# Zeros on TensorE until the input arrives, and a reordered start of a streaming encoder step on eight cores

### What is the reference?

```python
def half_swiglu(x, norm_g, w_in, w_out):
    h = rmsnorm(x, norm_g)
    gate, up = jnp.split(h @ w_in, 2, axis=-1)
    return x + 0.5 * ((jax.nn.silu(gate) * up) @ w_out)

def macaron_layer(x, ffn1, mix, ffn2, state_gla=None, cache_k=None, cache_v=None):
    x = half_swiglu(x, *ffn1)
    x, s_gla, k_keep, v_keep = token_mixing(x, *mix, state_gla=state_gla, cache_k=cache_k, cache_v=cache_v)
    x = half_swiglu(x, *ffn2)
    return x, s_gla, k_keep, v_keep
```

### What does the change do?

Seven plain f32 matmuls of a tile of zeros (`fs`, filled by DVE) go ahead of the first blocks on PE, into the norm's bank. ACT, not DVE, writes the high parts of x at the start, each followed by its own semaphore step; DVE writes only the low parts. PE multiplies the high parts of x first and each low part two k later. ACT splits four units, not three, before the list, and squares x only after that; it loads the set of tables that holds Ln and Exp first of all. The first norm stands behind unit 2 on PE, no longer behind units 0 and 1. The table's load moves behind the high parts on ACT's queue; the state's load moves to the start of the mixing stage, among the small loads there and ahead of the cached keys, with a semaphore of its own for which PE waits at its use (`OX`).

```diff
+FIRST, WARM = 4, 7
-def at_step(far):
-    found, done = [], far(0) - 1
+def at_step(far, first):
+    found, done = [], first - 1
...
-SPLITS_AT = at_step(ahead)
-LOWS_AT = at_step(lambda u: AHEAD_DVE)
+SPLITS_AT = at_step(ahead, FIRST)
+LOWS_AT = at_step(lambda u: AHEAD_DVE, AHEAD_DVE)
...
             def first_blocks():
+                pe.wait_ge(s_warm, 1)
+                for i in range(WARM):
+                    mm(norm_bank[:, :], fs[:, 0:P], fs[:, :])
+                def lows_of_x(k):
+                    pe.wait_ge(s_h, k + 1)
+                    for u in range(2):
+                        mm(banks[u][:, :], parts(u)[0][:, k * P:(k + 1) * P], hL[:, k], start=False, stop=False)
                 for k in range(KD):
-                    pe.wait_ge(s_h, k + 1)
+                    pe.wait_ge(s_high, k + 1)
                     for u in range(2):
                         if k == 0:
                             pe.wait_ge(s_wH, SPLIT_RANK[u])
-                        high = parts(u)[0][:, k * P:(k + 1) * P]
-                        mm(banks[u][:, :], high, hH[:, k], start=(k == 0), stop=False)
-                        mm(banks[u][:, :], high, hL[:, k], start=False, stop=False)
+                        mm(banks[u][:, :], parts(u)[0][:, k * P:(k + 1) * P], hH[:, k], start=(k == 0), stop=False)
+                    if k >= 2:
+                        lows_of_x(k - 2)
+                for k in (KD - 2, KD - 1):
+                    lows_of_x(k)
...
-                pe.wait_ge(s_const, 32)
-                norm(0)
...
+                    if name == (1, 0):
+                        pe.wait_ge(s_const, 16)
+                        norm(0)
...
+                    pe.wait_ge(s_state, 16)
                     v = gvo[0:NO, name * GDV:(name + 1) * GDV]
...
+            act.preload_act_table_set("natural_log_exp_and_others")
             split(0)
-            split(1)
-            act.dma_start(tab[:, :], table).then_inc(s_const, 16)
-            act.dma_start(state_s[:, :, :], state_in).then_inc(s_const, 16)
+            act.wait_ge(s_vec, 16)
             for k in range(KD):
                 act.wait_ge(s_x[k // 2], 16)
+                act.activation(hH[:, k], xT[:, k], ACT.Copy, scale=vec[:, G_FFN1 + k:G_FFN1 + k + 1]
+                               ).then_inc(s_high, 1)
+                if k == 0:
+                    split(1)
+            act.dma_start(tab[:, :], table).then_inc(s_const, 16)
+            for u in range(2, FIRST):
+                split(u)
+            for k in range(KD):
                 square(0, k)
-                if k == KD - 3:
-                    for u in range(2, AHEAD):
-                        split(u)
...
                     act.dma_start(cvc[:, :], cache_v).then_inc(s_mixin, 16)
+                    act.dma_start(state_s[:, :, :], state_in).then_inc(s_state, 16)
                     for g in range(SKV):
...
             dve.wait_ge(s_vec, 16)
+            dve.memset(fs[:, :], 0.0).then_inc(s_warm, 1)
             for k in range(KD):
-                dve.wait_ge(s_x[k // 2], 16)
-                split_in(k, G_FFN1)
+                dve.wait_ge(s_high, k + 1)
+                dve.scalar_tensor_tensor(out=hL[:, k], in0=xT[:, k], scalar=vec[:, G_FFN1 + k:G_FFN1 + k + 1],
+                                         in1=hH[:, k].bitcast(F32), op0=ALU.mult, op1=ALU.subtract
+                                         ).then_inc(s_h, 1)
...
-            dve.wait_ge(s_const, 32)
+            dve.wait_ge(s_const, 16)
```

More of the change, by code:

```diff
@@ L458, in build @@
         s_h = sem("s_h")
+        s_high = sem("s_high")
+        s_state = sem("s_state")
+        s_warm = sem("s_warm")
         s_sq = sem("s_sq")
```

### What did one profiled run look like?

The page is one execution under the profiler, slowest core; times in us unless marked ns, Lnnn a source line. Parts: engine busy times, 40 slices in busy tenths (PEclk is TensorE's granted clock), DMA queues, the critical chain, the costliest instruction groups (busy, mean ns, idle before and its releaser), DMA issues.

```text
span 744.8 us, 8050 instructions; the slowest of 8 cores (737.4 to 744.8 us)
## 1 busy us (share of the span) xinstructions
PE 703.3 (94%) x3013; PEld 522.5 (70%) x3013; DVE 439.0 (59%) x636; ACT 260.1 (35%) x323; POOL 258.0 (35%) x109
## 2 busy tenths in 40 slices
PE   3899999999999999999999889879999999899995
PEld 2688888888888888888887556657777645566563
DVE  5786645645645531111129579888854586687895
ACT  2622122122122131221222455333424343755664
POOL 2365444444444443444434555515434000000000
PEclk9999999999999999999999999979999999999998
DMA  8343332332332333233333634423547299999992
GB/s 252 122 142 114 97 100 86 96 101 87 90 103 87 91 89 98 86 94 92 105 110 83 204 113 145 147 76 114 186 144 264 70 320 320 339 315 340 330 328 80
DMA packets 33078, 114.69 MB, mean 154 GB/s; under 512 B 4352, under 2 KB 4960, under 8 KB 33040
## 3 DMA queue, kind: packets, MB, share of 16 engines
q1 hardware_dynamic: 31040, 111.05, 47.5%
q10 hardware_dynamic: 2000, 3.13, 1.3%
HBM read 112.56 MB, written 1.70 MB: 153 GB/s over the span
## 4 chain that ended last, share of the span: by engine, by line
PE 68%; DVE 15%; DMA 9%; issue 3%; ACT 3%; POOL 1%; SPq 0%; DVEq 0%; ACTq 0%
PE bank L591 67%; DMA raw<-f 8%; DVE wL L1039 2%; DVE gb L1254 1%; DVE small L1305 1%; ACT wH L884 1%; DVE hL L1046 1%; DMA xT<-x 1%; DVE sqsum L1052 1%; DVE kdec L1260 1%; POOL wL L585 1%; DVE hH L1045 1%; DVE small L1295 0%; PE bank L657 0%; DVE gv L1275 0%
## 5 line engine op out<-in xcount | busy, mean ns | idle before, releaser
L585 POOL TENSOR_TENSOR wL<-raw,wH 128x1024 fp32r<-128x1024 f32 (+1 forms) x105 | 257.8, 2460 | 314.4 <-ACT wH L884 314.4
L884 ACT ACTIVATE wH<-raw 128x1024 fp32r<-128x1024 f32 (+1 forms) x186 | 192.3, 1046 | 251.3 <-PE bank L591 187.2
L591 PE MATMUL bank<-hH,wH 128*128 128x512 f32 (+1 forms) x472 | 189.2, 401 | 13.8 <-DVE hL L1046 12.3
L591 PE MATMUL bank<-hL,wH 128*128 128x512 f32 (+1 forms) x472 | 187.1, 396 | 0.0
L591 PE MATMUL bank<-hH,wL 128*128 128x512 f32 (+1 forms) x472 | 182.8, 392 | 0.0
L1039 DVE TENSOR_TENSOR wL<-raw,wH 128x1024 fp32r<-128x1024 f32 x81 | 101.0, 1270 | 30.8 <-ACT wH L884 29.5
L591 PEld LDWEIGHTS bank<-hH,wH 128*128 128x128 f32 x472 | 90.3, 191 | 37.4 <-DVE hL L1046 13.0
L591 PEld LDWEIGHTS bank<-hL,wH 128*128 128x128 f32 x472 | 90.2, 191 | 21.3 <-issue 0.5
L591 PEld LDWEIGHTS bank<-hH,wL 128*128 128x128 f32 x472 | 88.9, 188 | 21.1
L591 PE MATMUL bank<-wH,hO 128*96 128x512 f32 x276 | 95.0, 426 | 2.0 <-DVE hO L1192 1.0
L1154 DVE TENSOR_TENSOR fp<-bank,rstd 128x512 f32<-128x512 f32 x22 | 15.2, 691 | 93.5 <-PE bank L591 93.4
(11 more groups left out here) (234 smaller groups left out, 644.1 us busy)
## 6 DMA issues: line engine op xcount, KB each, us to landing
raw<-mix SPq DMA_DIRECT2D x75, 512.0 KB, 4.7
raw<-f SPq DMA_DIRECT2D x66, 512.0 KB, 12.6
raw<-f1i SPq DMA_DIRECT2D x44, 512.0 KB, 3.5
raw<-f1o SPq DMA_DIRECT2D x16, 448.0 KB, 3.3
raw<-f1o SPq DMA_DIRECT2D x8, 512.0 KB, 3.5
xT<-x SPq DMA_DIRECT2D x4, 512.0 KB, 10.2
tab<-table ACTq DMA_DIRECT2D x1, 626.5 KB, 9.6
state_s<-state ACTq DMA_DIRECT2D x1, 512.0 KB, 12.3
```

The lines of the kernel that those rows point to most:

```text
L585: pool.tensor_tensor(low[:, 0:n], raw[RAW_SLOT[u][0]][:, 0:n], high[:, 0:n].bitcast(F32), ALU.subtract).then_inc(s_low_pool, 1)
L591: return pe.matmul(out, lhsT, rhs, start=start, stop=stop, skip_group_check=True)
L884: act.activation(wH[s][:, 0:n], raw[RAW_SLOT[u][0]][:, 0:n], ACT.Copy).then_inc(s_wH, 1)
```

### How long did it take before?

| | us |
|---|---|
| median of 3 runs | 747.42 (746.48 to 747.54) |
| the profiled execution: its time | 746.58 |
| its span on core 1, the slowest | 744.8 |
| spans of the eight cores | 738.2, 744.8, 743.3, 740.2, 744.2, 737.4, 737.4, 740.4 |
| PE busy, share of the span | 703.3 (94%) |
| DVE busy | 439.0 (59%) |
| ACT busy | 260.1 (35%) |
| POOL busy | 258.0 (35%) |

### What happened to the run time?

About level: a run takes 0.35% less time than it did.

The changed kernel takes 743.07 us (median of 20 runs, 741.17 to 746.29), the kernel before on the same chip 746.48 (20 runs). The ratio is 0.9965, with a 95% interval of 0.9953 to 0.9977: 2.6 us faster, 1.7 to 3.5. It is the ratio of the means; the medians differ by 3.4. In some executions, of the kernel before too, the cores of one die show a lower granted clock than the others and the time is some per cent longer; the ratios and means here leave these out. The execution that was profiled took 745.23 us with a span of 742.4 on core 2, its slowest; the other cores' spans lie between 733.0 and 739.6. So the profile that is shown belongs to the core on which the change worked worst, and two cores have to be read side by side. Over the 20 runs each of the eight cores was the slowest at least twice.

The account below looks back on a forecast made before the run. Unit 4's start, ahead of an unbroken first FFN on TensorE, was taken as the bound. Gains 4.1 + 1.52 + 0.71 less costs 1.43 and 0.5 gave 4.4 us: median 743.0 from 747.42, range 739.3 to 746.7.

Parts of the forecast that it names:

- The frame: Whole kernel: the change is worth what it moves unit 4's start at 36.38 us, less its cost in the mixing stage.
- Part 1: Start of PE: seven zero matmuls run from near 3.0 us, raise the clock and end near 12.3 (9.6 to 15.3).
- the first rival: Zeros at the start do not raise the clock and hold PE to 15.3 us; median 748.7; chance 0.08.
- Part 2: First blocks, units 0 and 1: with high parts on ACT they end at 23.5 instead of 27.61, gaining 4.1 us.
- The sign that was named for this failure: In the first blocks: PE waiting for a low part on DVE between 14 and 19 us would show the forecast wrong.
- the low end of 22.4: Earliest end of the first blocks, in us, if the zeros are never in the way.
- Part 3: First norm, moved behind unit 2: no wait for the squares, 1.52 us gained (0 if squares are 1.5 late).
- Part 4: Before units 3 and 4: unit 3's 0.71 us loss goes, but unit 4's late split brings a new 1.43 us stall.
- The 1.06 given for a start without the Tanh's load: Claimed size in us of the stall before unit 4 if no table load stood before the Tanh.
- Part 5: Mixing stage: the state load's issue on ACT delays three splits, costing 0.5 us through to the end (0 to 0.75).
- that rival: Mixing stage: the state load holds up the cached keys until near 410 us, eating the gain; 747.5; chance 0.04.
- The mixing clock: Mixing stage: clock falls, 3.4 to 4.1 us each, land elsewhere; one more 746.7 (chance 0.10), one fewer 739.3 (0.08).

Follow-up runs that it names:

- The run in which POOL waits: Changed kernel, with POOL starting unit 2's low part only when DVE has written all eight lows of x; ratio 0.9949 to the kernel before.
- the run with the state early: Changed kernel with the state's load back at the start, behind the table's on ACT's queue; ratio 0.9971 to the kernel before.
- Norm early: Changed kernel with the first norm right behind units 0 and 1 again; ratio 1.0008 to the kernel before.
- Zeros and the late norm: Kernel before plus seven zero matmuls, norm behind unit 2, four splits ahead and Ln/Exp tables loaded first; ratio 0.9985.

### Why was the prediction right, and which term was off?

- **The frame held.** Only unit 4's start and the mixing stage count. The forecast implied a second norm at 395.02 - 4.1 - 1.52 - 0.71 + 1.43 = 390.1 and an end of the first blocks at 23.5, 366.6 apart. Core 3 shows 390.43 and 23.79, core 2 396.63 and 30.03: 366.6 apart on both. So Parts 3 and 4 were right on every core to 0.1 us, and what differs between cores lies ahead of unit 2.
- **Part 1** held: the first real matmul followed the zeros at 10.7 to 11.9 (12.3 forecast), and their records shorten from 1.2 to 0.59 us while they run, so the first rival is out. The change of level came between 6.8 us (core 3) and 9.3 (core 0); the 5.9 us after PE's start, taken over from the kernel before, would be 9.2 to 9.5 on every core. But the zeros by themselves bring nothing in the kernel before, and 0.3 or 1.9 us at the second norm in the changed one, by the profile that is set beside: what they do is worth only what the operands' arrival lets through.
- **Part 2 is the mis-sized term**: 4.1 forecast, 1.3 measured as a mean (27.2 to 25.9), 3.4 at best (cores 3 and 5, 23.8 against that mean of before) and a loss of 2.4 to 2.8 on cores 6 and 2. The step that failed is "The lows: the second ends at about 14.3 after POOL, the rest at 0.7 each by 18.5; the last is needed near 19." It put POOL's unit 1 beside DVE's lows, but not unit 2, which ACT now splits as soon as its high parts are written. I used the price of the collision (2.86 us) for one low and left it out where the change itself moved POOL's work. The run in which POOL waits shows it: there no core waits for a low part, and the mean end is 24.3, 0.8 later than forecast. How much of the term is lost differs between executions: in the profile of the run with the state early the mean end is 24.4, a gain of 2.8. The sign that was named for this failure, PE waiting for a low part on DVE, came at 20 to 24 us and not between 14 and 19. Apart from that, the low end of 22.4 leaves out ACT's order: the third high part can't be there before 11.95 + 0.63 = 12.58, which gives 22.9.
- **Part 3** was right in kind, and too small as a mean: core 1 waited 1.52 for its squares, but the others 1.66 to 2.69, as the 2.68 of the earlier trace rows, and four ran at the lower clock behind it. From the end of the first blocks to the second norm the mean fell from 368.4 to 366.6: Parts 3 and 4 gave 1.8 instead of 0.8. That made up for a third of Part 2's shortfall.
- **Part 4** was right: 1.43 forecast, 1.53 to 1.57 on every core. The early split of unit 4 removes it, which shows that its place behind the norm and the Tanh's table load is the cause. The 1.06 given for a start without the Tanh's load does not come out of the rows: 1.43 less the whole load of 1.28 is 0.15, and with the load before Exp, as in the kernel before, they give 1.3 to 1.4. Nothing else rests on it.
- **Part 5**: 0.5 at the three splits, as forecast; only 0.24 to 0.26 passes on to the chain. The keys were not late (DVE's copy at 405.37 follows the work before it without a wait), so that rival is out too.
- **The sum** by these numbers is 1.3 + 1.8 - 0.26 = 2.8 us, measured 2.6 (1.7 to 3.5). The forecast of 4.4 lies above that interval. That the predicted time of 743.0 fits to 0.1 us is luck: the kernel before, too, ran 0.9 us faster beside it (746.48) than in the three runs shown ahead of the prediction, and the medians differ by 3.4 where the means differ by 2.6.
- **The mixing clock** stays open as a cause of small differences. In single profiles it took 206.2 us before and 207.2 after from the second norm to DVE's first write of `mB`, as a mean over the cores, and 138.9 and 137.9 from there to the end. These offset each other, and no run here separates them.

No part that was tried alone gains in the time: the late norm takes 0.9 us off the second norm, the zeros nothing. The change needs the later norm (Norm early gives back everything) and ACT's high parts with the order on PE that goes with them (Zeros and the late norm without them gain 0.8 us at the second norm), since each uncovers the other's wait. ACT's high parts alone were not tried.

### What carries over to other kernels?

When a change moves an instruction earlier on one engine, put on the time axis everything that it releases (here POOL's subtractions behind ACT's early splits), and price each overlap with the critical work, not only those that the old trace shows. Lifting PE's clock early pays only if the operands keep the faster pace; find the slowest producer first. And read every core: a change that averages 3 us here was worth 4.3 on six cores and less than nothing on two, the two that are hit can be others in the next run, and the slowest of the eight is the metric.

### What did the runs show of the hardware that was not expected?

The zeros raise the clock as ordinary matmuls do. On core 2 the tile view (shortest, median and longest record in ns) and the stretches of the zeros alone show it:

```profile
L595 PE MATMUL norm_bank<-fs x14: 592/592/1219, 3.4 to 10.8; 128*128 128x512 f32 x14
```

```profile
core 2: us, PE busy (x) PEld busy (x) DVE busy (x), PEclk, DMA share, GB/s
...
4.00:5.00 1.00, 1.00 (x2) 0.34 (x1) 0.00 (x0) 1.00 1.02 184
...
7.00:8.00 1.00, 1.00 (x4) 0.51 (x3) 0.00 (x0) 1.00 1.09 164
```

Fourteen records are seven matmuls. A record takes up to 1.219 us at first and 0.592 later, which is the lower and the upper level. The Trainium skill, "TensorE: Matmul & The Clock Gate", section "What's actually happening", names activity without asking for the operands' values, and the trace agrees. The granted clock reads 1.00 in both stretches all the same, so at the start of a span the level is read from the durations and the neighbouring starts, not from that column.

Beneath two of POOL's subtractions that follow each other two DVE low parts took 2.89 and 2.84 us, against 0.75 free. On core 2 the subtractions end at 20.67 and 23.44 and the lows at 21.24 and 24.00: each low waited for the end of one POOL instruction and was done some 0.57 us behind it, one low between two subtractions. And on cores 2 and 6 of the changed kernel PE fell back to the lower clock behind its waits of 1.0 and 2.0 us: the next 16 matmuls took 4.96 and 5.43 us instead of 3.89, so the waits cost half as much again. Without zeros, on core 2, waits of 0.40 and 2.02 us brought no fall:

```profile
23.64 0.73 PE L595 MATMUL bank<-hL,wH 128*128 128x512 f32 x2 [2.02 <-DVE hL L1112]
24.21 3.89 PE L595 MATMUL bank<-hH,wL 128*128 128x512 f32 x16
```

Why there was one in the one kernel and none in the other stays open.
